# Moving the fourth lane of split weights: from one array below z to two places behind whi and wlo

## The edit

The array `ringa` of two raw places, which lay between `x` and `z`, becomes two arrays of one place each, `ringa0` right behind `whi` and `ringa1` right behind `wlo`. The fourth lane's halves lie over them as before. `z` and `whi` move down by 16 KB in each partition, `wlo` by 8 KB, and everything from `hhi` on stays. Operations, their order, sizes and waits are unchanged.

```diff
         x = sb("x", [P, TT, D])
-        ringa = sb("ringa", [P, 2, SLOT])
         z = sb("z", [P, TT, ZW])
         whi = sb("whi", [P, RING_L, SLOT], F32R)
+        ringa0 = sb("ringa0", [P, SLOT])
         wlo = sb("wlo", [P, RING_L, SLOT], F32R)
+        ringa1 = sb("ringa1", [P, SLOT])
         hhi = sb("hhi", [P, KD, S], F32R)
...
-        whi4 = over("ringa", "whi4", [P, SLOT], F32R)
-        wlo4 = over("ringa", "wlo4", [P, SLOT], F32R, at=4 * SLOT)
+        whi4 = over("ringa0", "whi4", [P, SLOT], F32R)
+        wlo4 = over("ringa1", "wlo4", [P, SLOT], F32R)
...
-        places = [ringa[:, 0, :], ringa[:, 1, :], z[:, 0, head:head + SLOT], z[:, 1, head:head + SLOT],
+        places = [ringa0[:, :], ringa1[:, :], z[:, 0, head:head + SLOT], z[:, 1, head:head + SLOT],
                   z[:, 0, 0:SLOT], z[:, 1, 0:SLOT]]
```

## The computation

```python
for layer in range(DEPTH):
    h = rms_norm(x, norm1_w[layer])
    x = x + hybrid_mixer(h, ...)          # z = h @ w_in; retention, dilated attention, mLSTM; three branches; w_out
    h = rms_norm(x, norm2_w[layer])
    if layer % 2 == 0:
        x = x + swiglu(h, ffn_w_gate, ffn_w_up, ffn_w_down)
    else:
        x = x + moe_swiglu(h, ...)

def moe_swiglu(h, w_router, b_router, w_gate, w_up, w_down):
    ...
    for e in range(N_EXPERTS):            # 8, FE = 3584
        a = silu(ht @ w_gate[e]) * (ht @ w_up[e])
        out = out + gates[:, e:e + 1] * (a @ w_down[e])
```

## Baseline

| what | value |
|---|---|
| time, median of 3 runs | 1759.18 us (1758.77 to 1760.2) |
| profiled execution: time / span | 1759.04 us / 1757.3 us |
| granted TensorE clock, mean | 0.996 |
| PE busy | 1744.9 us, 99% |
| DVE busy | 1388.0 us, 79% |
| ACT busy | 1101.2 us, 63% |
| DMA, mean rate | 283 GB/s |
| expert weight loads | 112 each of gate, up and down, 1 MB each |
| whi split of an expert part (ACT L389) | 1925 ns |
| wlo split of an expert part (DVE L395) | 2289 ns |

### One profiled run, no edit

One profiled execution on the slowest core, in us unless ns is written; L12 is line 12 of the kernel. 1 busy time (PEld: TensorE's weight loads), 2 busy tenths in 40 slices (PEclk: granted clock), 3 DMA queues, 4 the chain that ended last, 5 costly groups with the idle time before them and its releaser, 6 DMA issues.

```text
span 1757.3 us, 22823 instructions
## 1 busy us (share of the span) xinstructions
PE 1744.9 (99%) x8418; PEld 1453.8 (83%) x8418; DVE 1388.0 (79%) x1179; ACT 1101.2 (63%) x976; POOL 87.6 (5%) x72
## 2 busy tenths in 40 slices
PE   9999999999999999999999999999999999999998
PEld 8888888888888888897888888888888888888887
DVE  7966587555688665879888889889888888898898
ACT  4445564434443566537777777777777777777775
POOL 1020000000000300001000000000000000000100
PEclk9999999999999999989999999999999999999999
DMA  8553365554445523557999999999999999999995
GB/s 318 192 192 120 120 240 216 192 191 133 179 168 176 183 72 121 214 216 264 400 348 413 381 351 407 373 365 396 347 399 385 348 413 372 358 403 373 369 413 197
DMA packets 218986, 497.11 MB, mean 283 GB/s; under 512 B 8080, under 2 KB 12432, under 8 KB 218768
## 3 DMA queue, kind: packets, MB, share of 16 engines
q1 hardware_dynamic: 215808, 483.70, 74.5%
q0 software_dynamic: 3120, 12.60, 1.8%
HBM read 490.49 MB, written 7.87 MB: 284 GB/s over the span
## 4 chain that ended last, share of the span: by engine, by line
PE 95%; DVE 2%; ACT 1%; DMA 1%; issue 0%; SPq 0%; DVEq 0%; ACTq 0%
PE ps L663 30%; PE ps L664 29%; PE ps L665 29%; PE ps L672 4%; PE ps L668 3%; DVE sb_wlo L395 1%; DMA sb_ringa<-in_w_in_dram 1%; ACT sb_w L1332 0%; DVE sb_wlo L366 0%; ACT sb_whi L359 0%; ACT sb_ahi L1389 0%; DVE sb_z L1706 0%; ACT L1332 0%; DVE sb_wlo L1657 0%; ACT sb_z L1382 0%
## 5 line engine op out<-in xcount | busy, mean ns | idle before, releaser
L395 DVE TENSOR_TENSOR sb_wlo<-sb_z,sb_whi 128x2048 fp32r<-128x2048 f32 x334 | 756.0, 2289 | 99.6 <-ACT sb_whi L389 99.0
L389 ACT ACTIVATE sb_whi<-sb_z 128x2048 fp32r<-128x2048 f32 x333 | 634.1, 1925 | 175.4 <-PE ps L665 171.2
L663 PE MATMUL ps<-sb_whi,sb_hhi 128*128 128x512 f32 (+1 forms) x1752 | 686.8, 392 | 3.5 <-DVE sb_wlo L395 2.5
L664 PE MATMUL ps<-sb_whi,sb_hlo 128*128 128x512 f32 (+1 forms) x1752 | 677.9, 387 | 0.0
L665 PE MATMUL ps<-sb_wlo,sb_hhi 128*128 128x512 f32 (+1 forms) x1752 | 677.5, 387 | 0.0
L663 PEld LDWEIGHTS ps<-sb_whi,sb_hhi 128*128 128x128 f32 x1752 | 329.7, 188 | 72.5 <-issue 4.5
L665 PEld LDWEIGHTS ps<-sb_wlo,sb_hhi 128*128 128x128 f32 x1752 | 329.6, 188 | 68.7
L664 PEld LDWEIGHTS ps<-sb_whi,sb_hlo 128*128 128x128 f32 x1752 | 330.0, 188 | 64.2
L366 DVE TENSOR_TENSOR sb_wlo<-sb_z,sb_whi 128x2048 fp32r<-128x2048 f32 (+1 forms) x74 | 158.5, 2146 | 82.1 <-ACT sb_whi L359 81.8
L359 ACT ACTIVATE sb_whi<-sb_z 128x2048 fp32r<-128x2048 f32 (+1 forms) x75 | 135.2, 1807 | 138.3 <-PE ps L665 138.2
L663 PE MATMUL ps<-sb_whi,sb_ahi 128*128 128x512 f32 x560 | 220.1, 393 | 1.1 <-DVE sb_alo L1614 1.1
(11 more groups left out here) (270 smaller groups left out, 986.5 us busy)
## 6 DMA issues: line engine op xcount, KB each, us to landing
sb_z<-in_moe_w_gate_dram SPq DMA_DIRECT2D x112, 1024.0 KB, 7.1
sb_z<-in_moe_w_up_dram SPq DMA_DIRECT2D x112, 1024.0 KB, 7.7
sb_z<-in_moe_w_down_dram SPq DMA_DIRECT2D x112, 1024.0 KB, 6.8
sb_ringa<-in_w_in_dram SPq DMA_DIRECT2D x43, 1024.0 KB, 4.8
sb_z<-in_w_in_dram SPq DMA_DIRECT2D x24, 1024.0 KB, 5.4
sb_z<-in_ffn_w_up_dram SPq DMA_DIRECT2D x10, 1024.0 KB, 5.0
sb_z<-in_ffn_w_gate_dram SPq DMA_DIRECT2D x10, 1024.0 KB, 4.9
sb_z<-in_ffn_w_down_dram SPq DMA_DIRECT2D x10, 1024.0 KB, 4.9
```

The source lines that it names most:

```text
L389: nc.scalar.activation(e_lane(s)[0], ringb[:, s % RING_B, :], ACT.Copy).then_inc(hi_done, 1)
L395: nc.vector.tensor_tensor(lo, ringb[:, s % RING_B, :], hi.bitcast(F32), ALU.subtract).then_inc(split, 1)
L663: nc.tensor.matmul(out, lh, rh, start=start, stop=False)
L664: nc.tensor.matmul(out, ll, rh, start=False, stop=False)
```

## Expected

The prediction took TensorE's matmuls to bound the kernel. Curing 72 slow fourth-lane parts would save 5.8 us, at most 7.9 us with the parts behind, giving 1752.5 us, range 1749.5 to 1760.0.

## On the chip

The kernel needs nearly the same time, 0.45% less.

The changed kernel takes 1752.51 us (median of 6 runs, 1750.17 to 1754.94) against 1759.4 us before: ratio 0.9955, 95% interval 0.9945 to 0.9966. It is faster by 6.9 us.

What follows compares the result with a forecast made beforehand.

Steps and rivals of the forecast that it cites:

- TensorE bounds it and only matmul speed can act: Whole kernel: waits 95% matmuls, TensorE never idle in expert stretches; moving buffers acts through matmul speed, no new wait seen.
- The slack that the prediction gave the DMA: Expert stretch: the DMA, like VectorE and ScalarE, was said to have slack while TensorE never idles.
- The slow lane and its price: Experts' lane 3 parts: 2.80 us against 2.72, part behind 0.03 more; 72 parts give 5.8 to 7.9 us.
- a property of the place: Fourth lane's raw places: slowness put down to lying no multiple of 64 bytes below whi and right below z.
- the other lanes' moves cost nothing: Other lanes: they move by 8 to 16 KB, in step with z or nearly so; nothing expected from it.
- The mixer's raw places: Mixer: its raw places only feed splits ahead of a busy TensorE, so nothing expected.
- The feared case: Experts: nearness to landing loads slows two of four lanes, adding about 6.7 us, 1766 us; chance of slower 0.11.

## Afterwards

### Why the prediction was right on the time, and what it had wrong of the cause

**The main cause.** The weights are the moving operand of each matmul and the activations its stationary one. Where the weight arrays and the activation arrays begin at the same position modulo 256 bytes, a matmul of 512 columns starts 2.72 / 12 = 0.227 us before the next (a part of the weights, 1 MB, is 12 matmuls and takes 2.72 us); where both halves of the weights are out of step by 32 or 64 bytes, it is 2.80 / 12 = 0.233 us. In the kernel before, the fourth lane alone was out of step, by 32 bytes; its new home continues arrays that are in step. Two runs show it from both sides: with the new layout kept and only the activation arrays moved on by 32 bytes, all four lanes took 2.80 us a part and the kernel 1791.39 us; with the fourth lane left at its old address and everything behind z moved on by 224 bytes, so that it was in step, it took 2.72 us a part and the kernel 1752.71 us, as with the change (1752.51 us).

**TensorE bounds it and only matmul speed can act: right, but one reading in it does not hold.** After the change the chain of waits is still 95% matmuls and an expert stretch has TensorE busy 100.00 of 100 us; no new wait shows. The slack that the prediction gave the DMA there is not in its row, which has the DMA engines at a mean busy share of 0.99. It did no harm: after the change the transfers kept up, at 375 instead of 370 GB/s. The Trainium skill says in TensorE: Matmul & The Clock Gate (Step-by-step: what each phase is for) that "Loading the next tile's weights doesn't steal SBUF read bandwidth from the running matmul." Whether bandwidth is involved no run here shows, but the two operands are not independent in time: moving nothing but the stationary arrays (and what lies behind them) by 32 bytes added 0.08 us to every 12 matmuls.

**The slow lane and its price: right.** The prediction read from the starts of matmuls that parts of the fourth lane took 2.80 us instead of 2.72 and the part behind each 0.03 us more, and summed 5.8 to 7.9 us over 72 such parts (nine of the 42 in each of eight experts). Measured: an expert went from 119.33 to 118.42 us, 7.3 us over eight experts, and the kernel from 1759.4 to 1752.51 us, so 6.9 us. The part behind the fourth lane got its 0.03 us back.

**That it is a property of the place: wrong.** The prediction named two differences of the old place, that it lay no multiple of 64 bytes from the other lanes, and that it lay right below z, where loads land. With the lane kept there and moved 32 bytes, a multiple of 64 from the others, it stayed at 2.80 us a part and the kernel at 1759.89 us: 64 bytes are not enough. And the distance that counts is not the one to the other lanes: with all four lanes at equal spacing and only the activations moved, all were slow (2.80 us a part). With the fourth lane at its old address and the rest brought into step it was fast: the neighbourhood does nothing. That agrees with the Trainium skill, SBUF — State Buffer (SBUF: two separate sides), by which DMA and engines reach SBUF through separate ports and cannot contend. That the time came out all the same is luck in this step: the new places, chosen for another reason, happen to cure the true cause as well.

**That the other lanes' moves cost nothing: right, for a reason not given.** whi moved by 16 KB and wlo by 8 KB, both multiples of 256 bytes, so they stayed in step with the activations. The mixer's raw places, which moved too, cost nothing either: in the two traces the same weight matmuls of mixer and dense layer start 1.1 us apart at about 250 us and still 1.1 us apart at about 770 us. The feared case, a second slow lane and 1766 us, did not come about (such a lane has 11 parts in an expert, so 88 x 0.08 = 7.0 us, where the prediction put 84 parts); but a careless pad does worse than that. With 32 bytes put before and behind the high half of the fourth lane the kernel took 1794.25 us, with 32 bytes around both halves 1782.85 us.

**What stays open.** No run shows why the relative position counts, nor whether 128 bytes would do as period for matmuls whose halves lie alike. Of two halves that lie differently against the activations, the one in step was not fast by itself: with high halves out of step and low halves in step, parts took 2.80 to 2.81 us, no less than with both out of step.

### What to carry to other kernels

Where TensorE is busy throughout, compare the spacing of its matmuls by buffer: a few nanoseconds in one lane of a ring can be a layout effect, and cost no instruction to remove. Lay moving and stationary arrays out at equal positions modulo 256 bytes (shown here for fp32r matmuls of 512 columns), and keep pads and odd tiles between them to multiples of that; here a stray 32 bytes ahead of the activations cost 2.2% (1791.39 against 1752.51 us). And test such a cause from both sides, by moving the suspect and by moving its partners, since moving the suspect alone here spoke for the wrong theory.

### What the runs showed of the hardware that was not expected

- A fixed 0.08 us on 12 matmuls (6.7 ns each, 2.9%) for moving against stationary operands out of step by 32 or 64 bytes; with high halves out by 128 and low halves by 64 bytes 0.05 us, with high halves out by 64 and low halves in step 0.08 to 0.09 us.
- Shifts by 64 or 128 bytes, which keep every array's offset within 64 bytes, slowed lanes that had not been meant to change (2.72 to 2.77 us and more), because their position against the activations had changed.
- The slow spacing lasts a little beyond the slow lane: before the change, the part behind the fourth lane still took 2.74 to 2.75 us.
